# First steps of the second layer's tables moved from the merge stage into the attention outputs ahead of it

## The chip, the cores and the metric

The kernel runs on the 8 NeuronCores of one Trainium2 chip, all with the same program. Cores 0 to 3 take one sequence of 2048 latent tokens each, cores 4 to 7 four prompts of 256 tokens each, laid out in the same 2048 token slots. Nothing is exchanged between cores, so each core's time stands alone. The metric is the device time of the slowest core, in microseconds (us). PE is TensorE, DVE VectorE, ACT ScalarE, POOL GpSimd and SP SyncE, which here only issues DMAs.

## The reference, cut to what matters

Two layers, each with a diagonal state-space branch (S5), a gated linear attention branch (GLA), a merge of the two and an output projection:

```python
a_bar = jnp.exp(lam * dt)                       # per layer and direction: the S5 tables
b_bar = ((a_bar - 1.0) / lam)[..., None] * b_c  # are made from these two alone
...
y_a = y_a * jax.nn.silu(gate_a)
y_b, gla_s = gla_branch(q, k, v, g_low, p, gla0)   # ends in a head-wise rmsnorm of the outputs
y_b = y_b * jax.nn.silu(gate_b)
merged = jax.nn.sigmoid(m_a) * (y_a @ p['w_pa']) + jax.nn.sigmoid(m_b) * (y_b @ p['w_pb'])
x = x + gate * (merged @ p['w_o'])
```

The S5 recurrence is computed in blocks of 16 tokens, which needs tables of powers of `a_bar` (0 to 16) times `b_bar` or times `C`. They depend on weights only, so layer 1's can be made at any time in layer 0.

## The kernel before, in words

The program is written by hand for each engine: every engine has its own list of instructions in a fixed order, and semaphores tie the lists together. A stage is one function per engine (`pe_...`, `dve_...`, `act_...`). Where two pieces of work are to run beside each other, the second is a Python generator and the first calls `step` on it at chosen points, so each `yield` is a possible cut. Nothing is reordered later. What matters here lies in layer 0, in this order:

- **Attention outputs**, `pe_out`, `dve_out`, `act_out`. They run over 8 items (2 heads by 4 tiles of 512 tokens) for the first pair of heads (c = 0), then for the second pair (c = 1). For an item i PE makes the scores of item i+1, the norm sum of item i-1 and the output sums of item i. DVE multiplies the scores of item i+1 by a causal mask (`Pm`) and then does `scaled(i-1)`, two operations on `ors` and `yb`. ACT squares the sums of item i (`osq`) and takes the root of item i-1 as Ln and Exp (`orl`, `ors`). The sums of item i wait for `scaled(i-2)`, the norm sum of item i for its square.
- **Merge**, `pe_merge`, `act_merge`, `dve_merge`: 64 tiles q = 0 to 63. In tiles 0 to 31 (part 0) PE does 8 matmuls of `hT` and 4 of `ya`, ACT a Sigmoid, DVE one multiplication into `mg`. In tiles 32 to 63 (part 1) `yb` takes the place of `ya` and DVE has two operations, through `tAb`. PSUM holds two tiles, so PE's tile q waits for DVE's first operation of tile q-2. Beside it run layer 1's tables: `dve_tables(1)`, `act_tables(1)`, `pe_tables(1)`, stepped every third tile.
- **Output projection**, `pe_wo`, `dve_wo`, `act_wo`: four tiles of 512 tokens, with 64 matmuls each into `ps`, added by DVE into `xo`, which SP loads (`sp_xo`); the loads of tiles 1 to 3 go where the tables' work space was, and wait in `tables_end` until all stores of tables have landed.

`dve_tables` starts with a chain of small operations: the exponents `lrd`, `th`, then `ang` and `mag` (4 operations), a shift of `ang`, four operations that bring the angles into range (`dve_range`), then, after ACT's Exp and Sin, the powers `apw`, 13 small operations to `zoh`, and 12 to `bbar` (two directions by 6). Copies to bf16 (`bbb`, `Cb`, `Dd`) follow. The rest, the bulk, is 16 products (`BtT` and `GTc`, 8 rounds of each), each in three pieces of two operations on 128x1024. PE transposes and multiplies them in 16 chunks, ACT copies the results out, SP stores them. ACT's part of the first chain is an Exp of `ldt`, an Exp of `mag` and a Sin (`sc`); Sin is in another function table than Exp and Ln, and Sigmoid in a third.

POOL issues all loads of weight blocks into a ring of 7 buffers (`pool_w`), each when the block seven before it has been used, and also computes `AA`, powers of the decay, in `pool_tables`, which waits for `apw`:

```python
pool_w("m0", l, 0)
if l == 0:
    pool_wgu(1)
    pool_tables(1)
pool_w("wo", l, 3)
```

So before the change the loads behind the merge's first two blocks stand behind `apw` in POOL's list. `p0` and `m0` are the two blocks that 8 tiles of part 0 need together; there are 4 pairs in each part.

## Time and profile before

| | us |
|---|---|
| median of 3 runs | 1579.44 |
| lowest, highest | 1572.81, 1658.0 |
| the profiled execution's own time | 1581.1 |
| its span on its slowest core (7) | 1580.1 |
| spans of the 8 cores | 1563.6 to 1580.1 |

| engine | busy us | share of the span |
|---|---|---|
| PE | 1159.3 | 73% |
| DVE | 992.8 | 63% |
| ACT | 638.9 | 40% |
| POOL | 112.7 | 7% |

The spans start at the first instruction; times in rows are counted from there. The two dies' median spans are 1568.7 and 1573.7 us with mean granted clocks of 0.833 and 0.832. On core 7 the second pair's outputs run from about 565 to 599 us, layer 0's merge from 599 to 840, the projection and the next layer's norm from 840 to 938.

### The profile page before, as it was taken

The page shows a single profiled execution, that of the slowest core. Times are in us where ns is not written, and L with a number is a line of the kernel's source. Part 1 is how long each engine was busy: PE and PEld are TensorE (multiplying, and loading weights), DVE is VectorE, ACT ScalarE, POOL GpSimd, SP SyncE. Part 2 cuts the span into 40 slices and gives each one's busy share as a digit, 9 for nine tenths or more (in the row PEclk, how much of TensorE's full clock was granted, in tenths as well). Part 3 has the DMA queues.
Part 4 walks back from the last instruction along what each step waited for, and adds up shares of the span by engine and source line. Part 5 has one row for each costly group of instructions (what it writes and reads, how often), then busy time and mean ns, then how long its engine had stood idle before and what let it go on. Part 6 is the DMA issues. An engine that isn't in the chain of part 4 may idle for free.

```text
span 1580.1 us, 21004 instructions; the slowest of 8 cores (1563.6 to 1580.1 us)
## 1 busy us (share of the span) xinstructions
PE 1159.3 (73%) x7648; PEld 632.1 (40%) x7648; DVE 992.8 (63%) x1461; ACT 638.9 (40%) x1077; POOL 112.7 (7%) x175
## 2 busy tenths in 40 slices
PE   0234387918877687699888848945877678999995
PEld 0022285415434453244343328413444454444442
DVE  5989926893444664599994832985554564235555
ACT  2328313344656654133332452344556564222222
POOL 2025000020000002000000000000000000000000
PEclk9855589958988557799999979977999656999997
DMA  9828689392110100556657879311120300339214
GB/s 168 174 36 127 123 196 167 40 131 64 24 17 18 28 11 19 64 90 130 100 88 119 253 165 139 74 14 61 24 34 15 51 21 1 40 58 234 29 54 160
DMA packets 171316, 132.68 MB, mean 84 GB/s; under 512 B 52624, under 2 KB 145360, under 8 KB 170960
## 3 DMA queue, kind: packets, MB, share of 16 engines
q0 software_dynamic: 86560, 41.00, 22.9%
q1 hardware_dynamic: 84656, 90.34, 22.7%
q8 instruction: 63, 1.03, 0.3%
q14 instruction: 37, 0.30, 0.1%
HBM read 132.76 MB, written 39.55 MB: 109 GB/s over the span
## 4 chain that ended last, share of the span: by engine, by line
PE 54%; DVE 25%; ACT 9%; issue 7%; DMA 4%; POOL 0%; SPq 0%; DVEq 0%; ACTq 0%; POOLq 0%
PE ps L1680 10%; PE ps L1163 7%; PE ps L1682 5%; PE ps L1740 4%; PE ps L1302 4%; PE ps L1014 4%; PE ps L1295 3%; PE ps L705 2%; PE ps L1242 2%; DVE p L834 2%; DVE p L829 2%; PE ps L1517 1%; PE ps L1556 1%; DVE p L832 1%; PE ps L1069 1%
## 5 line engine op out<-in xcount | busy, mean ns | idle before, releaser
L1680 PE MATMUL ps<-hT,wbf 128*128 128x512 bf16 x1024 | 251.1, 390 | 35.7 <-DVE tAb L1713 13.4
L1695 ACT ACTIVATE sg<-ps 128x512 f32<-128x512 f32 x128 | 76.3, 597 | 281.4 <-PE ps L1682 274.8
L1680 PEld LDWEIGHTS ps<-hT,wbf 128*128 128x128 bf16 x1024 | 99.0, 100 | 169.1 <-issue 63.9
L1740 PE MATMUL ps<-mg,wbf 128*128 128x512 bf16 x512 | 117.3, 392 | 13.2 <-DVE xo L1760 8.9
L1163 PE MATMUL ps<-hT,wbf 128*128 128x512 bf16 x512 | 111.0, 379 | 2.6 <-issue 2.6
L1709 DVE TENSOR_TENSOR mg<-sg,ps 128x512 bf16<-128x512 f32 x64 | 43.8, 685 | 97.9 <-ACT sg L1695 97.1
L460 POOL DMA_DIRECT2D wbf<-w_in x42 | 37.1, 886 | 812.5 <-PE ps L1682 323.2
L1740 PEld LDWEIGHTS ps<-mg,wbf 128*128 128x128 bf16 x512 | 51.1, 100 | 78.5 <-issue 22.5
L705 PE MATMUL ps<-sq,onesD 128*128 128x512 bf16 x96 | 32.9, 493 | 66.1 <-ACT sq L700 66.0
L1163 PEld LDWEIGHTS ps<-hT,wbf 128*128 128x128 bf16 x512 | 49.8, 98 | 62.9 <-issue 3.0
L1713 DVE TENSOR_TENSOR tAb<-sg,ps 128x512 f32<-128x512 f32 x64 | 43.9, 686 | 47.6 <-ACT sg L1695 46.0
L1295 PE MATMUL ps<-hT,wbf 128*128 128x512 bf16 x256 | 73.1, 437 | 0.0
L1682 PE MATMUL ps<-ya,wbf 128*128 128x512 bf16 x256 | 69.9, 398 | 0.0
L1302 PE MATMUL ps<-wbf,hT 128*128 128x256 bf16 x512 | 62.3, 276 | 10.4 <-ACT VT L1371 10.4
L1403 DVE TENSOR_TENSOR_SCAN CS<-maskc,LSP 128x512 f32<-128x512 bf16 x32 | 37.4, 1211 | 51.3 <-ACT LSP L1369 51.3
L1014 PE MATMUL ps<-wbf,hT 128*128 128x256 bf16 x512 | 59.8, 282 | 10.7 <-ACT hT L724 9.8
L1682 PE MATMUL ps<-yb,wbf 128*128 128x512 bf16 x256 | 65.7, 379 | 0.0
L1760 DVE SCALAR_TENSOR_TENSOR xo<-ps,gate_l,xo 128x512 f32<-128x512 f32 x64 | 45.5, 747 | 31.4 <-PE ps L1740 30.9
L1014 PEld LDWEIGHTS ps<-wbf,hT 128*128 128x128 bf16 x512 | 57.8, 146 | 13.3 <-issue 11.6
L1197 PE MATMUL ps<-Tz,Ut 128*128 128x256 bf16 x128 | 22.0, 301 | 55.8 <-ACT Eb L1150 54.6
L1302 PEld LDWEIGHTS ps<-wbf,hT 128*128 128x128 bf16 x512 | 48.8, 99 | 22.0 <-issue 13.8
L1410 DVE TENSOR_TENSOR QE<-ps,LSP 128x512 bf16<-128x512 f32 x32 | 20.8, 692 | 57.2 <-ACT LSP L1375 57.2
(226 smaller groups left out, 2187.4 us busy)
## 6 DMA issues: line engine op xcount, KB each, us to landing
wbf<-w_in POOLq DMA_DIRECT2D x32, 512.0 KB, 10.0
wbf<-w_mod POOLq DMA_DIRECT2D x24, 512.0 KB, 16.4
xt<-x SPq DMA_DIRECT2D x4, 2048.0 KB, 40.0
tb_gt<-GTc SPq DMA_DIRECT2D x16, 512.0 KB, 4.3
tb_bt<-stg SPq DMA_DIRECT2D x32, 256.0 KB, 3.7
Bt<-tb_bt SPq DMA_DIRECT2D x2, 4096.0 KB, 17.6
GT<-tb_gt SPq DMA_DIRECT2D x16, 512.0 KB, 5.7
xo<-x SPq DMA_DIRECT2D x4, 2048.0 KB, 21.0
```

The source lines that it names most:

```text
L705: mm = pe.i.matmul(PS[bank][:], onesD[:], sq[:, c * 512:(c + 1) * 512], start=(c == 0), stop=(c == 7))
L1014: mm = pe.i.matmul(PS[s % 8][:, wb * 256:(wb + 1) * 256], V(hT, 8 * T, kt * T + s, [[16, 128]]), wv[wb][:, kt, :], start=(kt == 0), stop=( ...
L1163: mm = pe.i.matmul(PS[q % 8][:], wv[:, kt, (oc % 2) * 128:(oc % 2 + 1) * 128], hTs(kt, tt * 512, 512), start=(kt == 0), stop=(kt == 7))
L1295: mm = pe.i.matmul(PS[bank][:], wv[:, kt, :], hTs(kt, tt * 512, 512), start=(kt == 0), stop=(kt == 7))
L1302: mm = pe.i.matmul(PS[5][:, ni * 256:(ni + 1) * 256], hTs(kt, (n + ni) * 128, 128), wv[:, kt, :], start=(kt == 0), stop=(kt == 7))
L1680: pe.i.matmul(b1[:], wm[:, kt, oc2 * 128:(oc2 + 1) * 128], hTs(kt, tt * 512, 512), start=(kt == 0), stop=(kt == 7))
L1682: mm = pe.i.matmul(b2[:], wp[:, kt, oc2 * 128:(oc2 + 1) * 128], src[:, kt * T + tt * 512: kt * T + (tt + 1) * 512], start=(kt == 0), stop= ...
L1695: s_ma.inc(act.i.activation(SG[q % 2][:], PS[(q % 2) * 2][:], AF.Sigmoid), l, part, b, oc2, tt)
L1709: s_mv.inc(dve.on(dve.i.tensor_tensor(mg[:, o:o + 512], SG[q % 2][:], ps2[:], ALU.mult), s_ma, l, part, b, oc2, tt), l, part, b, oc2, tt)
L1713: s_mv.inc(dve.on(dve.i.tensor_tensor(tAb[:], SG[q % 2][:], ps2[:], ALU.mult), s_ma, l, part, b, oc2, tt), l, part, b, oc2, tt)
L1740: mm = pe.i.matmul(PS[q % 6][:], wv[oc // 2][:, kt, (oc % 2) * 128:(oc % 2 + 1) * 128], mg[:, kt * T + tt * 512: kt * T + (tt + 1) * 512], ...
L1760: s_wov.inc(dve.on(dve.i.scalar_tensor_tensor(xs, PS[q % 6][:], gate_l[:, oc:oc + 1], xs, ALU.mult, ALU.add), s_wom, l, tt, oc), l, tt, oc)
```

## The change

`among_gla` gives layer 1's table tiles other addresses, so that the first chain's tiles lie where nothing of the second pair's outputs does. The two generators are made before the outputs, handed to `act_out(0, 1)` and `dve_out(0, 1)`, and taken on by the merge. SP loads the five parameters once the first pair's outputs are done. DVE does its chain up to `bbar` in pieces between the items, ACT its Exp at item 1, its Exp and Sin at item 4. In the merge a table piece stands in 7 of 8 tiles, one piece each, in place of three in every three; PE's and ACT's chunks come after pieces 2, 8, 11, 14 and so on up to 53. POOL issues three more pairs' and a single block's loads (to `p0`, block 3) ahead of `AA`.

```diff
@@ sp_tab_params
-            sp.wait_ge(s_ov, 0, 1, 1, NTT - 1)
-            sp.wait_ge(s_om, 0, 1, 1, NTT - 1)
+            sp.wait_ge(s_ov, 0, 0, 1, NTT - 1)
+            sp.wait_ge(s_om, 0, 0, 1, NTT - 1)
@@ dve_tables
-        dve_range(s_tv, (l, "rr"), t.tA[:], t.tB[:], t.ang[:])
+        for _ in dve_range_steps(s_tv, (l, "rr"), t.tA[:], t.tB[:], t.ang[:]):
+            yield
...
+        if l == 1:
+            yield "prelude"
+            dve.wait_ge(s_ov, 0, 1, 1, NTT - 1)
+            dve.wait_ge(s_om, 0, 1, 1, NTT - 1)
@@ act_tables
-            act.wait_ge(s_ov, 0, 1, 1, NTT - 1)
-            act.wait_ge(s_om, 0, 1, 1, NTT - 1)
+            act.wait_ge(s_om, 0, 0, 1, NTT - 1)
+            act.wait_ge(s_lgv, 0, 1, 1, NTT - 1, "KE")
@@ act_out
+            if tab is not None and i in (1, 4):
+                step(tab)
             act.wait_ge(s_om, l, c, *ITEMS[i])
@@ dve_out
+        pieces = [0, 2, 2, 2, 0, 2, 1, 2]
...
+            if tab is not None:
+                step(tab, pieces[i])
         scaled(NI - 1)
+        if tab is not None:
+            while next(tab) != "prelude":
+                pass
@@ merge
+    def pieces_at(q):
+        return (q + 1) * 7 // 8
+    FOLLOW = [2, 3, 4] + [6 * (n // 2) + 8 + 3 * (n % 2) for n in range(16)]
+    def follow_at(q):
+        return sum(1 for f in FOLLOW if pieces_at(q - 1) < f <= pieces_at(q))
@@ pe_merge, act_merge
-                if q % 3 == 0:
-                    step(tab)
+                step(tab, follow_at(q))
@@ dve_merge
-                if q % 3 == 0:
-                    whole = False
-                for _ in range(1 if q % 3 < 2 else 20):
-                    if not whole:
-                        whole = next(tab, "slot") == "slot"
+                for _ in range(pieces_at(q) - pieces_at(q - 1)):
+                    while next(tab, "") in ("slot", "fill"):
+                        pass
@@ prog_pool
-            pool_w("m0", l, 0)
+            pool_w("p0", l, 3)
```

On DVE, in the second pair's outputs, between the scaling of one item and the masks of the next (`ors` and `yb` are the scaling, `Pm` the masks). Before:

```order
L1616 SCALAR_TENSOR_TENSOR ors_241<-ps,vecs_72,ors_241 128x512 [waits o_a]
L1617 TENSOR_TENSOR yb<-yb,ors_241 128x512 [waits o_w]
L1610 TENSOR_TENSOR Pm_226<-ps,mask_57 128x512 [waits o_mm,sc_mm]
L1610 TENSOR_TENSOR Pm_227<-ps,mask_57 128x512 [waits sc_mm]
L1616 SCALAR_TENSOR_TENSOR ors_242<-ps,vecs_72,ors_242 128x512 [waits o_a]
```

After, at items 1 and 2:

```order
L1666 TENSOR_TENSOR yb<-yb,ors_243 128x512 [waits o_w]
L826 TENSOR_TENSOR lrd_145<-lam_141,ldt_142 128x32 [waits tab_a]
L826 TENSOR_TENSOR th_144<-lam_141,ldt_142 128x32
L832 TENSOR_TENSOR ang_146<-th_144,kk 128x272 [waits tab_v]
L833 TENSOR_TENSOR mag_148<-lrd_145,kk 128x272
L832 TENSOR_TENSOR ang_146<-th_144,kk 128x272
L833 TENSOR_TENSOR mag_148<-lrd_145,kk 128x272
L835 TENSOR_SCALAR ang_146<-ang_146 128x2x272 [waits tab_v]
L1659 TENSOR_TENSOR Pm_228<-ps,mask_57 128x512 [waits tab_v,o_mm,sc_mm]
L1659 TENSOR_TENSOR Pm_229<-ps,mask_57 128x512 [waits sc_mm]
L1665 SCALAR_TENSOR_TENSOR ors_244<-ps,vecs_72,ors_244 128x512 [waits o_a]
```

Seven table operations now stand ahead of the masks and of the next item's scaling; in the later gaps stand 2 (item 2), 2 (item 3), 15 (item 5: `apw` and `zoh`), 2 (item 6) and 4 (item 7), and 6 behind the last item.

On ACT, in the same outputs, at item 4. After (before, the two table rows stand in the merge):

```order
L1627 ACTIVATE ors_244<-orl 128x512 [waits o_v,o_a]
L941 ACTIVATE mag_148<-mag_148 128x544 [waits o_a,tab_v]
L942 ACTIVATE sc_147<-tB_150 128x1088
L1644 ACTIVATE osq_240<-ps 128x512 [waits o_mm]
L1622 ACTIVATE orl<-ps,eps_t 128x512 [waits on_mm]
L1627 ACTIVATE ors_243<-orl 128x512 [waits o_v,o_a]
```

The Exp and the Sin stand between item 3's root and item 4's square, and wait for DVE's range steps of item 3.

On POOL, ahead of layer 1's `AA` (`wbf` are the ring's buffers). Before:

```order
L460 DMA wbf_47<-w_pa 128x4x256 [waits gl_mm]
L460 DMA wbf_48<-w_in 128x8x256 [waits qkv_mm]
L466 DMA wgu<-gla_wg_up 16x2x256 [waits lg_mm]
L508 COPY AA_139<-apw_147 128x2x16 [waits par2_1,tab_v]
L508 COPY AA_139<-apw_147 128x2x16
```

After:

```order
L496 DMA wbf_48<-w_in 128x8x256 [waits qkv_mm]
L496 DMA wbf_49<-w_pa 128x4x256 [waits qkv_mm]
L496 DMA wbf_50<-w_in 128x8x256 [waits qkv_mm]
L496 DMA wbf_44<-w_pa 128x4x256 [waits qkv_mm]
L496 DMA wbf_45<-w_in 128x8x256 [waits qkv_mm]
L496 DMA wbf_46<-w_pa 128x4x256 [waits qkv_mm]
L502 DMA wgu<-gla_wg_up 16x2x256 [waits lg_mm]
L544 COPY AA_139<-apw_138 128x2x16 [waits par2_1,tab_v]
```

Five loads that stood behind `AA` now stand ahead of it, and wait only for projections of q, k and v.

## Rows read from the trace of the kernel before

**Rows 1.** Stages: start:end us, busy (count) PE, PEld, DVE, ACT, POOL; clock, DMA, GB/s.

```profile
565.00:599.00 34.00, 28.18 (x201) 19.50 (x201) 22.74 (x35) 17.13 (x28) 0.00 (x0) 0.50 0.02 5
725.00:823.00 98.00, 84.59 (x464) 39.60 (x463) 94.93 (x105) 32.60 (x63) 6.12 (x8) 1.00 0.69 113
```

**Rows 2.** Timeline of PE, merge opening: start, busy, work [idle before <- releaser].

```profile
639.87 3.57 PE L1680 MATMUL ps<-hT,wbf 128*128 128x512 bf16 x8 [8.97 <-DMA wbf<-w_in]
```

**Rows 3.** Timeline of POOL, first operation of AA.

```profile
621.58 0.40 POOL L508 COPY AA<-apw 128x32 f32<-128x32 f32 x2 [116.08 <-DVE apw L801]
```

**Rows 4.** Short stretches of the first chain in the merge, columns as in Rows 1.

```profile
608.15:611.10 2.95, 2.25 (x12) 0.85 (x10) 2.78 (x8) 2.41 (x3) 0.00 (x0) 1.00 0.03 6
611.70:615.50 3.80, 3.80 (x19) 1.76 (x18) 3.48 (x6) 0.60 (x1) 0.00 (x0) 1.00 0.00 0
616.90:620.00 3.10, 2.14 (x10) 0.78 (x8) 0.00 (x0) 3.06 (x4) 0.00 (x0) 1.00 0.00 0
620.05:621.50 1.45, 0.00 (x0) 0.00 (x0) 1.36 (x2) 1.44 (x2) 0.00 (x0) 1.00 0.00 0
629.40:631.90 2.50, 1.49 (x7) 0.49 (x5) 2.18 (x14) 0.60 (x1) 2.50 (x4) 1.00 0.36 42
650.87:652.48 1.61, 0.00 (x0) 0.00 (x0) 1.59 (x4) 0.00 (x0) 0.00 (x0) 0.96 0.00 0
```

**Rows 5.** Timeline of ACT, the table load ahead of Sin.

```profile
617.58 1.28 ACT L896 ACT_TABLE_LOAD   x1
```

**Rows 6.** Timeline of PE in the second pair's outputs, one item.

```profile
582.25 1.03 PE L1550 MATMUL ps<-QE,SH 64*128 64x128 bf16 x8
585.69 1.03 PE L1550 MATMUL ps<-QE,SH 64*128 64x128 bf16 x8
```

**Rows 7.** Timeline of DVE in the same outputs, an item, and the last.

```profile
583.74 0.75 DVE L1616 SCALAR_TENSOR_TENSOR ors<-ps,vecs,ors 128x512 f32<-128x512 f32 x1 [0.77 <-ACT ors L1581]
597.33 0.75 DVE L1616 SCALAR_TENSOR_TENSOR ors<-ps,vecs,ors 128x512 f32<-128x512 f32 x1 [1.88 <-ACT ors L1581]
```

**Rows 8.** Timeline of ACT in the same outputs, square of item 4.

```profile
584.35 0.60 ACT L1596 ACTIVATE osq<-ps 128x512 bf16<-128x512 f32 x1 [0.64 <-PE ps L1556]
```

**Rows 9.** DMA issues, 597 to 607 us: KB, us from issue to landing.

```profile
Dcol<-s_d SPq DMA_DIRECT2D x1, 16.0 KB, 2.9
```

**Rows 10.** Timeline of DVE in the merge, tiles of part 0, part 1 and the last.

```profile
606.56 0.69 DVE L1709 TENSOR_TENSOR mg<-sg,ps 128x512 bf16<-128x512 f32 x1 [7.67 <-ACT sg L1695]
679.07 0.67 DVE L1709 TENSOR_TENSOR mg<-sg,ps 128x512 bf16<-128x512 f32 x1
688.10 0.68 DVE L1709 TENSOR_TENSOR mg<-sg,ps 128x512 bf16<-128x512 f32 x1
731.39 0.69 DVE L1713 TENSOR_TENSOR tAb<-sg,ps 128x512 f32<-128x512 f32 x1 [0.17 <-DVE GTc L836]
753.97 0.69 DVE L1713 TENSOR_TENSOR tAb<-sg,ps 128x512 f32<-128x512 f32 x1 [0.17 <-DVE GTc L836]
837.93 0.69 DVE L1713 TENSOR_TENSOR tAb<-sg,ps 128x512 f32<-128x512 f32 x1 [1.18 <-ACT sg L1695]
```

**Rows 11.** Timeline of PE, the merge's end and the projection's start.

```profile
827.75 0.61 PE L947 MATMUL ps<-ident_b,BtT 128*128 128x128 bf16 x8
829.20 1.90 PE L1680 MATMUL ps<-hT,wbf 128*128 128x512 bf16 x8
831.80 1.89 PE L1680 MATMUL ps<-hT,wbf 128*128 128x512 bf16 x8
840.45 25.82 PE L1740 MATMUL ps<-mg,wbf 128*128 128x512 bf16 x112 [1.94 <-ACT Kb L915]
```

**Rows 12.** Timelines of ACT, DVE and PE in the projection.

```profile
850.55 2.00 ACT L700 ACTIVATE sq<-xo 128x1024 bf16<-128x1024 f32 x2 [10.83 <-DMA tb_a<-AA]
867.64 4.49 DVE L763 TENSOR_TENSOR xo<-xo,pet 128x2048 f32<-128x2048 f32 x2 [10.94 <-DMA xo<-x]
873.13 5.82 PE L1740 MATMUL ps<-mg,wbf 128*128 128x512 bf16 x16 [6.87 <-DVE xo L1760]
```

More of the change, by code:

```diff
@@ L193, in __init__ @@
         def __init__(self, start, tag):
+            if tag == "_1":
+                return self.among_gla(tag)
+            self.q1 = self.q2 = None
             r = Region(start)
@@ L229, in __init__, with among_gla @@
             self.p3 = b("p3", 512, F32)
+        def among_gla(self, tag):
+            W = 4 * 16 * NK
+            b = lambda n, c, dt: r(n + tag, c, dt)
+            r = Region(158080)
+            self.Ddg, self.zoh = b("Ddg", 512, F32), b("zoh", 64, F32)
+            r = Region(169120)
+            self.Bc, self.Cc, self.bbar = b("Bc", 512, F32), b("Cc", 512, F32), b("bbar", 1024, F32)
+            r = Region(201888)
+            self.apw, self.AA, self.p3 = b("apw", W, F32), b("AA", 256, F32), b("p3", 512, F32)
+            self.lam, self.ldt, self.Dcol = b("lam", 64, F32), b("ldt", 32, F32), b("Dcol", 32, F32)
+            self.th, self.lrd = b("th", 32, F32), b("lrd", 32, F32)
+            assert r.top <= 210080
+            r = Region(119168)
+            self.ang, self.sc, self.mag = b("ang", W, F32), b("sc", W, F32), b("mag", W // 2, F32)
+            assert r.top <= 131488
+            r = Region(139680)
+            self.tA, self.tB = b("tA", W, F32), b("tB", W, F32)
+            self.q1, self.q2 = b("q1", 256, F32), b("q2", 256, F32)
+            assert r.top <= 151936
+            r = Region(160928)
+            self.Kb = [b("Kb%d" % i, 1920, BF16) for i in range(2)]
+            assert r.top <= 169120
+            r = Region(177312)
+            self.BtT = [b("BtT%d" % i, 2048, BF16) for i in range(2)]
+            self.GTc = [b("GTc%d" % i, 2048, BF16) for i in range(2)]
+            self.p1, self.p2 = b("p1", 1024, F32), b("p2", 1024, F32)
+            assert r.top <= 201888
+            r = Region(210080)
+            self.K0, self.Dd, self.bbb, self.Cb = b("K0", 512, BF16), b("Dd", 512, F32), b("bbb", 1024, BF16), b("Cb", 512, BF16)
+            self.stg = [b("stg%d" % i, 1024, BF16) for i in range(2)]
     TAB = [Tab(tab0_start, "_0"), Tab(tab1_start, "_1")]
@@ L1696, in act_merge, with dve_merge @@
             if l == 0:
-                if q % 3 == 0:
-                    step(tab)
-        drain(tab)
-    def dve_merge(l):
-        tab = dve_tables(1) if l == 0 else iter(())
+                step(tab, follow_at(q))
+        if l == 0:
+            drain(tab)
+    def dve_merge(l, tab):
         s_mv.inc(dve.on(dve.i.tensor_copy(gate_l[:], modv[:, 16:24]), s_mod, l, "gate"), l, "gate")
@@ L1715, in dve_merge @@
             if l == 0:
[L1716 to L1721 removed]
+                for _ in range(pieces_at(q) - pieces_at(q - 1)):
+                    while next(tab, "") in ("slot", "fill"):
+                        pass
+        if l == 0:
+            drain(tab)
         if l == 0:
```

42 lines of the change are left out of this document (24 added, 18 removed).

## The prediction

> **What bounds the kernel now.** I cut the span into stages first. The span of core 7 is 1580.1 us and its execution's own time 1581.1, so 1.0 lies around the span; the sum below is against this execution, which is 1.7 us above the median of 1579.44.
>
> The view by stage shows two stages that matter. From 725 to 823, well inside layer 0's merge, DVE is busy 94.93 of 98.00 us and PE 84.59: DVE sets the pace with table pieces and tiles, PE is close behind, at the full clock of 2.4 GHz. From 565 to 599, the second pair's outputs, PE is busy 28.18 of 34.00 and DVE 22.74, and the granted clock is 0.50, which is 1.2 GHz [rows 1]. There DVE has room, but little for each item.
>
> Then the timelines of the merge's opening. PE waits 8.97 us for weights [rows 2]. The weights are late because POOL stood 116.08 us before `AA`, waiting for DVE's `apw` [rows 3], with their loads behind it. So the first chain of the tables, with little work in it, opens the merge with stalls of all engines: DVE's operations of tiles 0 and 16 start at 606.56 and 679.07, 4.53 us a tile. In the steady part tiles of part 0 come every (688.10 - 679.07) / 3 = 3.01 us, those of part 1 every (753.97 - 731.39) / 6 = 3.76 [rows 10].
>
> **The change, part by part.** I rebuild three stretches.
>
> *Outputs of the second pair.* An item takes 585.69 - 582.25 = 3.44 us, PE back to back [rows 6]. DVE idles 0.77 us of it, ahead of the scaling [rows 7]. PE's sums of item 3 start about 0.5 us after `scaled(1)` is done, so 0.77 and 0.5 are the room. The pieces cost, from the same operations in the merge: exponents, angles and shift 2.95 less one tile operation of 0.60, 2.35 us; range steps 3.80, near half each at items 2 and 3; `apw` 1.45; `zoh` 2.50 [rows 4].
> Item 1: 2.35 - 0.77 - 0.5, +1.1 us on PE. Item 2: 1.65 more against 0.77, +2.0 in all. Item 3: 2.15 more; the angles are ready for ACT at about 586.3. ACT then needs 3.06 for Exp, a table load and Sin [rows 4], and squares item 4 at 589.4, where it did at 584.35 [rows 8]: +5.1. Going back to Ln needs a second load of 1.28 [rows 5] behind the square, which leaves the root 5.6 late. From there `scaled(4)` is 5.6 late, `apw` and `zoh` add 3.95 behind it against 0.77, and the last sums are 8.5 late. Item 7's four `bbar` operations (about 1.9) fit into the 1.88 us that DVE idles before the last scaling [rows 7], and the six behind it (2.7) into the 7.67 us before the first tile [rows 10]. If that cover were gone they would cost 2.7 on the path. **+8.5 us**; from below, if DVE's and ACT's delays overlap fully, +5 (ACT's alone); from above, the sum of what exceeds the room in each gap, 1.6 + 0.9 + 1.4 + 4.3 + 3.2, +11.4.
> The wait for parameters moves too. The release is `scaled` of the first pair's last item, at 568.5; four issues under half a us apart and the last one's landing, 2.9 us [rows 9], make 573.4, just where ACT comes to its Exp at item 1. Nothing is queued behind on SP but table stores that are not due. I take 0; a later landing goes one for one onto the square of item 1, above a quarter of a us.
>
> *Merge.* PE's price of a tile is 831.80 - 829.20 = 2.60 and of a chunk 829.20 - 827.75 = 1.45 [rows 11]. A piece on DVE is 3.01 - 0.60 = 2.41, a tile operation 0.60 in part 0; in part 1 the pair is 3.76 - 2.43 = 1.33. I keep the merge's start at 599.27 and count the 8.5 separately.
> Tiles 1 to 8 are DVE's: the first tile operation as before at 606.56; tile 1 at 608.0, then `bbb` to `Dd`, 1.61 [rows 4], and seven pieces with 0.6 each and `K0` (0.7): tile 7 is at 627.6, tile 8 at 631.3. PE's tile 9 starts at 628.4.
> Tiles 9 to 31 are PE's: 23 x 2.60 + 7 chunks x 1.45 = 70.0, an average of 3.04 against DVE's 0.60 + 7/8 x 2.41 = 2.71. Tile 32 starts on PE at 698.4 and DVE takes it at 701.9.
> Tiles 32 to 53 are DVE's: 22 x 1.33 + 19 x 2.43 = 75.4 (PE would need 3.0 a tile), so tile 54 is at 777.3 and the pieces end with it. PE's tile 56 starts at 778.1, and 8 tiles and 2 chunks, of which none stands behind tile 63 any more, bring tile 63's DVE operation to 778.1 + 7 x 2.60 + 2.9 + 3.5 = 802.7, where it was at 837.93 [rows 10]. The projection starts 1.7 us behind it, where it was 2.5 behind [rows 11]: 36.0 earlier. A chunk beside a tile without a piece leaves each engine waiting now and then; I take off 2. **-34 us.** The bounds: PE alone, 64 tiles, 16 chunks, `K0` and the slow first tile, is 193 us, which would be -45; and if only the stalls of the opening went and the tiles kept their 3.01 and 3.76, tile 16 would come at 631.3 + 8 x 3.01 = 655.4 in place of 679.07 [rows 10], which is -24.
> POOL now issues five loads of 512 KB beside the projections of q, k and v. The nearest stretch, from 565 on, has a DMA share of 0.02 [rows 1], so I take 0; at the worst the 2.5 MB would hold up the start of the second pair's states by a us or two.
>
> *Projection.* PE runs ahead of DVE by 14 of the 64 groups of 8 matmuls, 25.82 us, and then waits 6.87 for the second tile of `xo`; its next 16 matmuls take 5.82, where at the full clock 16 take 3.46. DVE had waited 10.94 for that load, which was issued only at 850.5 when all table stores had landed; ACT's row with its wait on `tb_a` ends at the same time [rows 11, 12]. The last chunk now comes after tile 60, 7.8 us before PE is through, and the stores land 7.5 to 13 us earlier, counted from the projection's start. PE needs `xo` 27.2 - 20.3 = 6.9 us earlier. So the stall goes and with it the slow matmuls: 6.87 + 2.36, **-9 us**. From above 0, if DMA is what bounds it: next late is then the same load. The rest of the projection, norm by norm, follows PE and keeps its length.
>
> Sum: +8.5 - 34 - 9 = -34.5, 1581.1 - 34.5 = 1546.6. I say **1546 us**, 2.2% below. Layer 1 has no tables and stays; POOL's other order does nothing there.
>
> **One rule of the notes.** The load's row is 1.28 us and the Sin behind it starts 1.30 after it [rows 5, 4]: nothing is added to it in this trace. The Trainium skill, page "ScalarE: Activation LUTs", section "What ACT_TABLE_LOAD costs", puts a drain of about 1.38 us beside each load of 1283 ns, 2.66 in all. By it the two switches in the outputs would take 2.8 us more, and the time would be 1549; the trace decides here, and disagrees.
>
> **The rivals.**
> *The projection keeps its stall.* DMA's queues are full from 840 on, and the load of 2 MB took 17 us (850.5 to 867.6). If issuing it earlier only makes it share the engines with stores and weights longer, the 9 us shrink to 0 to 4: gain 26 to 30, 1551 to 1555. For it speaks the load's duration, against it that in the merge the share is 0.69 [rows 1], with room where the load would now begin. Chance 0.20.
> *The pieces fit worse.* In the outputs every gap's excess is paid (11.4), or in the merge PE and DVE miss each other at each piece-less tile and chunk, (0.6 us x 16). Either takes 3 to 10 off: gain 24 to 31, 1550 to 1557. For it speaks that two engines with loads of 3.04 and 2.71 behind a buffer of two tiles seldom reach the larger one's average. Chance 0.20.
> *The outputs hide more.* If the delays overlap and the merge comes to within 2 us of its average, gain 38 to 41, 1540 to 1543. Chance 0.08.
> *Slower.* The merge's price of 2.60 holds at the full clock. If PE's shorter waits, spread over all tiles, took the clock to 1.2 GHz, a tile would cost twice, 5.2. From 14 such tiles on (14 x 2.6 = 36) the change is slower; with all 64, 130 us slower. Before, tiles with 0.8 to 0.9 us of waiting each kept the clock at 1.00 through 98 us [rows 1], and the new merge waits less. Chance 0.02.
> *The change does not do what it says:* the lists show the chain ahead of the merge on DVE and ACT and five loads ahead of `AA`, so only a wait in it could keep it from running there, above all the parameters. If they came 20 us late, the gain would shrink to 15: 1566. Chance 0.02.
>
> **How the numbers follow.** The forecast, 1543 to 1549, has 0.48; the rivals 0.20, 0.20, 0.08, 0.02 and 0.02. The line of 2%, which is about what a measurement of this kernel can tell from no change, lies at 1549 against the profiled execution and 1548 against the median, a few us above my number. Faster by over 2%: the forecast nearly whole and the case below it, 0.53; slower 0.02; within 2% the rest, 0.45. The range takes the cases around the forecast and the median's own spread of a few us: 1537 to 1560.
>
> **What would show it.** Right: in the outputs PE waits once for about 4 us for ACT's square and DVE's table rows fill its gaps; POOL's `AA` runs there, and no weight wait is in the merge; DVE's first tile operation to its last take about 196 us; `xo` waits go from the projection and its 112 matmuls run on. Wrong: parameters landing behind ACT's item 1, tiles of part 0 slower than 3.1 us or of part 1 slower than 3.5, DVE waiting for `xo` still, or a granted clock below 1.00 in the merge.

## The result, and the profile after

The changed kernel takes 1553.04 us, the median of 4 runs (1550.47 to 1554.32), against 1579.44. The ratio is 0.984 with an interval of 0.982 to 0.987: 1.6% faster, some 25 us, where 34.5 were forecast. It lies in the range and inside the 2% that count as no change, though the interval leaves no doubt of a gain. Every median given here is over executions in the chip's fast state, without those of a second, slower state such as the 1658.0 us in the table of the time before; the kernel before, run again beside the experiments, then has 1576.9 to 1577.9. The profiled execution took 1551.88, its span is 1550.8, and its slowest core is now 2; before it was 7. The page's first part (busy us, share, instructions), of core 2:

```profile
PE 1128.4 (73%) x7553; PEld 629.6 (41%) x7648; DVE 993.2 (64%) x1461; ACT 634.7 (41%) x1074; POOL 117.9 (8%) x175
```

DVE is as busy as before. PE's 1128.4 can't be set against the 1159.3 of core 7 before, since 95 of core 2's 7648 matmul records are missing. On the four cores whose records are complete in both traces (1, 3, 5 and 7) PE is busy 11 us less in the mean (1143.0 after 1154.1) for the same work, as fewer matmuls ran at the lower clock.

The view by core (span, mean granted clock): in these two executions core 7 won 37.7 us (from 1580.1), core 2 only 23.6 (from 1574.4).

```profile
core 2: 1550.8 us, clock 0.837
...
core 7: 1542.4 us, clock 0.835
```

So I cut the three stages of the forecast on every core. **Outs** runs from DVE's last operation on `yb` for the first pair to the merge's first matmul, **merge** to the projection's first, **proj** to the next layer's first. Mean of 8 cores, with the lowest and highest:

| | outs | merge | proj |
|---|---|---|---|
| before | 31.4 | 239.8 (238.6 to 241.5) | 92.5 (88.3 to 98.0) |
| after | 40.0 | 211.3 (207.8 to 214.0) | 87.5 (86.8 to 88.9) |
| difference | +8.5 | -28.5 | -5.0 |
| forecast, on core 7 | +8.5 | -34 | -9 |

The three give -25.0. The mean of the cores' spans, over all executions compared here, falls from 1568.4 (28 of them) to 1544.3 (9 of the changed kernel), -24.1. What lies outside the three stages differs from execution to execution and has no part in the change. On core 7 it was 7.7 us shorter in the profiled execution after than in the one before: 4.5 ahead of the outputs and 3.2 behind the projection.

*Outputs.* The stage view (columns as in [rows 1]) and then the timelines of PE, ACT and POOL on core 7:

```profile
562.00:602.00 40.00, 26.98 (x194) 18.49 (x191) 33.06 (x65) 20.32 (x30) 8.89 (x28) 0.50 0.07 17
725.00:823.00 98.00, 83.83 (x440) 39.24 (x441) 79.53 (x93) 30.69 (x59) 7.00 (x8) 0.97 0.55 103
```

```profile
585.40 0.58 PE L1579 MATMUL ps<-osq,onesH 128*128 128x512 bf16 x1 [2.74 <-ACT osq L1644]
...
596.57 1.01 PE L1596 MATMUL ps<-QE,SH 64*128 64x128 bf16 x8 [3.60 <-DVE yb L1666]
...
581.71 0.66 ACT L941 ACTIVATE mag<-mag 128x544 f32<-128x544 f32 x1 [1.17 <-DVE tB L793]
582.37 1.28 ACT L942 ACT_TABLE_LOAD   x1
583.66 1.11 ACT L942 ACTIVATE sc<-tB 128x1088 f32<-128x1088 f32 x1
584.68 0.58 ACT L1644 ACTIVATE osq<-ps 128x512 bf16<-128x512 f32 x1
585.28 1.28 ACT L1622 ACT_TABLE_LOAD   x1
...
590.84 0.43 POOL L544 COPY AA<-apw 128x32 f32<-128x32 f32 x2 [81.88 <-DVE apw L843]
```

The square of item 4 is late behind Exp, load and Sin, and PE waits 2.74 us for it; two items on, the scaling is late behind `apw` and `zoh`, 3.60. DVE is busy 33.06 of 40.00 us, where it had 22.74 of 34.00 [rows 1]. POOL's `AA` runs here, 30 us earlier than in [rows 3], and no core's merge waits for weights any more.

*Merge.* The tiles keep their forecast pace. Counted from the merge's start, the sum put DVE's first operation of tiles 8, 32 and 54 at 32.0, 102.6 and 178.0 us, and on core 3 they come at 31.3, 102.9 and 179.4. But one stall is new, on all 8 cores, 3.4 to 9.7 us for ACT, around tiles 36 to 38. On core 7, timelines of ACT, DVE and PE, then of SP:

```profile
726.77 1.07 ACT L955 COPY stg<-ps 128x512 bf16<-128x512 bf16 x2 [9.71 <-DMA tb_bt<-stg]
...
729.25 0.69 DVE L1777 TENSOR_TENSOR tAb<-sg,ps 128x512 f32<-128x512 f32 x1 [5.95 <-ACT sg L1760]
...
730.08 3.42 PE L1745 MATMUL ps<-hT,wbf 128*128 128x512 bf16 x8 [7.00 <-DVE tAb L1777]
...
735.65 1.90 PE L1745 MATMUL ps<-hT,wbf 128*128 128x512 bf16 x8
...
701.97 0.61 SPq L683 DMA_DIRECT2D xo<-x  x1
702.67 0.60 SPq L594 DMA_DIRECT2D tb_gt<-GTc  x1
703.36 12.68 SPq L589 DMA_DIRECT2D tb_bt<-stg  x2
```

ACT copies a chunk's result into one of two staging buffers `stg`, and may do so once the store of the chunk two before has landed. It waits 9.71 us for that, with the Sigmoid of the next tile behind it, so DVE waits, so PE; and PE's next 8 matmuls take 3.42 in place of 1.90. The granted clock of 725 to 823 is 0.97, where it was 1.00. SP had the chunk's stores behind the load of `xo`'s first tile in its list, and that load waits for the merge's tile 31. A short wait of ACT is hidden: on core 3 it is 3.38 us, no wait of PE near it is longer than 0.97, and the merge is 207.8.

Core 2's merge of 213.5 is long for another reason in the main. The store makes PE wait 1.92 us there, but earlier, in the 128 small matmuls of `K0`, PE stands still for 2.18 us behind the 96th:

```profile
621.49 0.56 PE L980 MATMUL ps<-Cb,bbb 64*16 64x16 bf16 x32 [2.18 <-issue]
```

This pause is taken up at the end of the account.

*Projection.* Timelines of PE and SP on core 7:

```profile
817.16 27.79 PE L1803 MATMUL ps<-mg,wbf 128*128 128x512 bf16 x128 [2.34 <-DVE mg L1778]
...
811.42 6.93 SPq L683 DMA_DIRECT2D xo<-x  x3
```

SP issues the three loads ahead of the projection's first matmul, where it was 10 us behind it [rows 12], and PE runs 128 matmuls on without the 6.87 us of [rows 12]. On cores 2 and 3 the same 128 take 1.6 to 1.7 us longer, as the first eight behind the wait of 2.34 run at the lower clock.

### The profile page after: what moved, and what is told of

Same layout as the page of the kernel before. It is cut to its first block, busy times and chain, and to the rows that moved or that the text cites. A ratio compares the mean times of both kernels' runs of the same rounds, so it can differ in the third digit from the quotient of the medians.

```text
span 1550.8 us, 20906 instructions; the slowest of 8 cores (1536.8 to 1550.8 us)
## 1 busy us (share of the span) xinstructions
PE 1128.4 (73%) x7553; PEld 629.6 (41%) x7648; DVE 993.2 (64%) x1461; ACT 634.7 (41%) x1074; POOL 117.9 (8%) x175
## 3 DMA queue, kind: packets, MB, share of 16 engines
q8 instruction: 63, 1.03, 0.3%
## 4 chain that ended last, share of the span: by engine, by line
PE 55%; DVE 24%; ACT 9%; issue 8%; DMA 2%; another core or an unknown queue 0%; DVEq 0%; SPq 0%; ACTq 0%
PE ps L1745 11%; PE ps L1209 7%; PE ps L1803 6%; PE ps L1747 5%; PE ps L1060 4%; PE ps L1348 4%; PE ps L1341 4%; PE ps L741 2%; PE ps L1288 2%; DVE p L876 2%; DVE p L871 1%; PE ps L1115 1%; DVE E L1189 1%; DVE T L1160 1%; DVE T L1158 1%
## 5 line engine op out<-in xcount | busy, mean ns | idle before, releaser
L1745 PE MATMUL ps<-hT,wbf 128*128 128x512 bf16 x995 | 242.0, 385 | 24.1 <-DVE tAb L1777 10.5
L1209 PE MATMUL ps<-hT,wbf 128*128 128x512 bf16 x500 | 110.0, 379 | 2.6 <-issue 1.9
L496 POOL DMA_DIRECT2D wbf<-w_in x42 | 37.1, 888 | 821.1 <-PE ps L1747 336.4
L1803 PEld LDWEIGHTS ps<-mg,wbf 128*128 128x128 bf16 x512 | 50.6, 99 | 70.6 <-issue 13.1
L1341 PE MATMUL ps<-hT,wbf 128*128 128x512 bf16 x240 | 72.8, 454 | 2.8 <-issue 2.6
L1747 PE MATMUL ps<-ya,wbf 128*128 128x512 bf16 x254 | 66.6, 384 | 0.1
L1060 PEld LDWEIGHTS ps<-wbf,hT 128*128 128x128 bf16 x512 | 58.2, 146 | 13.1 <-issue 11.3
```

What stands on the lines that cost most here:

```text
L1060: mm = pe.i.matmul(PS[s % 8][:, wb * 256:(wb + 1) * 256], V(hT, 8 * T, kt * T + s, [[16, 128]]), wv[wb][:, kt, :], start=(kt == 0), stop=( ...
L1209: mm = pe.i.matmul(PS[q % 8][:], wv[:, kt, (oc % 2) * 128:(oc % 2 + 1) * 128], hTs(kt, tt * 512, 512), start=(kt == 0), stop=(kt == 7))
L1341: mm = pe.i.matmul(PS[bank][:], wv[:, kt, :], hTs(kt, tt * 512, 512), start=(kt == 0), stop=(kt == 7))
L1745: pe.i.matmul(b1[:], wm[:, kt, oc2 * 128:(oc2 + 1) * 128], hTs(kt, tt * 512, 512), start=(kt == 0), stop=(kt == 7))
L1747: mm = pe.i.matmul(b2[:], wp[:, kt, oc2 * 128:(oc2 + 1) * 128], src[:, kt * T + tt * 512: kt * T + (tt + 1) * 512], start=(kt == 0), stop= ...
L1803: mm = pe.i.matmul(PS[q % 6][:], wv[oc // 2][:, kt, (oc % 2) * 128:(oc % 2 + 1) * 128], mg[:, kt * T + tt * 512: kt * T + (tt + 1) * 512], ...
```

## The experiments

**The store behind a wait.** After, with SP's load of `xo`'s first tile one round of stores later in its list:

```diff
@@ prog_sp
-                step(tab, 12)
+                step(tab, 13)
                 sp_xo(l, 0)
```

> The changed kernel with one edit: SP issues the load of the projection's first tile (xo, 2 MB) one table chunk later, so the stores of round 3's first chunk stand ahead of it. Theory A (a store of a staging tile lands late because SP holds it behind that load, first in its own list, then in the DMA engines, and ACT stops in the merge until it has landed): ACT's waits on the staging store near tile 37, 3.4 to 9.7 us on the eight cores, go to 0 to 2; the merge takes 206 to 209 us on every core where it takes 208 to 214 now; the time falls by 4 to 7 us against the changed kernel, to about 1547. Theory B (the DMA engines are simply full there, whatever the order): the wait moves to the next chunk with about the same length and the time stays within 2 us of 1553.

Measured: 1548.27 us, the median of three runs, ratio to before 0.9815 (0.9795 to 0.9836), 4.8 us below the changed kernel. ACT's wait is gone from all 8 cores. The merge is 209.6 in the mean: 207.8 to 208.5 on five cores, and 212.0 to 212.3, outside the forecast's range, on three that have the pause in `K0`. SP on core 7:

```profile
701.83 0.36 SPq L589 DMA_DIRECT2D tb_bt<-stg  x1
706.76 0.62 SPq L683 DMA_DIRECT2D xo<-x  x1
713.66 0.36 SPq L589 DMA_DIRECT2D tb_bt<-stg  x1
```

The store leaves ahead of the load now. How long it takes to land is in the view of DMA issues (KB, us from issue to landing), first for the changed kernel's store of 703.36, then for this kernel's of 701.83:

```profile
tb_bt<-stg SPq DMA_DIRECT2D x1, 256.0 KB, 23.3
...
tb_bt<-stg SPq DMA_DIRECT2D x1, 256.0 KB, 2.6
```

In the changed kernel ACT had copied this chunk by 696.96, so SP's list held the store back for 6.4 us, and the DMA engines, with the 2 MB ahead of it, for some 21 more.

Part of the gain is taken back in the projection: 88.7 us in the mean, where it was 87.5. On 7 of 8 cores the eight matmuls behind the wait of 2.34 us now run at the lower clock, on core 0 for instance (29.47 for 125 records, where core 7 had 27.79 for 128):

```profile
816.18 29.47 PE L1803 MATMUL ps<-mg,wbf 128*128 128x512 bf16 x125 [2.34 <-DVE mg L1778]
```

The cores' mean span falls by 1.1 us only (1544.3 to 1543.2). The reverse, one round earlier (`step(tab, 11)`), tells whether it is the place in the list or the traffic:

> The changed kernel with SP's load of xo's first tile one chunk's stores earlier in its list, the reverse of the first experiment. The load itself goes out at the same time, since it waits for the merge's tile 31 either way; only one more chunk's stores stand behind it. Theory A (the wait of ACT for a landed store comes from SP's list, where stores stand behind a wait for tile 31): the wait grows by up to a chunk's distance, 5 to 8 us, on all cores, some of it hidden by the second staging buffer; the merge 216 to 222 us, median 1557 to 1561. Rival B (the 2 MB of xo on the DMA engines is what holds the store up, wherever the stores stand in the list): the wait stays at 3 to 10 us and the median at 1553.

Measured: 1562.37, ratio 0.990 (0.987 to 0.993), 9 us above the changed kernel; merge 220.2 in the mean, and ACT waits 10.5 to 13.1 us on every core. Core 7's ACT, and SP with the load at the same moment as before (702.64 against 701.97):

```profile
719.45 1.07 ACT L955 COPY stg<-ps 128x512 bf16<-128x512 bf16 x2 [10.95 <-DMA tb_bt<-stg]
...
702.64 0.62 SPq L683 DMA_DIRECT2D xo<-x  x1
703.35 0.60 SPq L589 DMA_DIRECT2D tb_bt<-stg  x1
...
tb_bt<-stg SPq DMA_DIRECT2D x1, 256.0 KB, 16.0
```

The load goes out at the same time, one more round stands behind it, and the stall is longer: the place in SP's list decides. The three positions 11, 12 and 13 give merges of 220.2, 211.3 and 209.6 us. But what the place does is to put the store behind the load, and the longer part of the delay is then the landing beside it. Here the list held the store of 703.35 back for 15 us (its copy ended at 688.40) and it took 16.0 to land (the last row). With a landing of 2.6 us it would have been there at 706.0, and ACT came to need its buffer at 708.5; in the changed kernel it would have been 706.0 against 717.1. So by this estimate the time in the list alone would have stopped ACT in neither kernel, and rival B is right about what holds the store up and wrong that the place doesn't matter. In the kernel with position 13 the store of 713.66 still takes 16.9 us to land, but its buffer is not needed sooner.

**POOL's order alone.** Before, with the five loads ahead of `AA`:

```diff
@@ prog_pool
-            pool_w("m0", l, 0)
+            pool_w("p0", l, 3)
```

> The kernel before with the one edit on GpSimd alone: loads of weights up to the fourth block of part 0 stand ahead of the row decays. Theory A (weights behind POOL's wait are one of several stalls of the opening): the 8.97 us wait for weights in the merge and the slow clock behind it go, 9 to 12 us off the time, and the waits for Sin and for Dd stay. Theory B (they cover each other: the tables' first chain would have held the merge as long): under 3 us off. Theory C (the loads, which now run beside the projections of q, k and v, cost what they give): no change, with a longer stage ahead of the outputs.

Measured: 1564.9, ratio 0.992 (0.989 to 0.995), some 12 us below before. Merge 227.9 in the mean. The chain is then what is left in the merge's opening, on core 7 on DVE and PE:

```profile
615.64 1.36 DVE L801 TENSOR_TENSOR apw<-sc,mag 128x544 f32<-128x544 f32 x2 [3.94 <-ACT sc L896]
...
636.63 1.78 PE L934 MATMUL ps<-Cb,bbb 64*16 64x16 bf16 x128 [4.98 <-DVE Dd L851]
```

And the other way round, the changed kernel without that line:

```diff
@@ prog_pool
-            pool_w("p0", l, 3)
+            pool_w("m0", l, 0)
```

> The changed kernel with POOL's five loads of weight blocks behind AA again, as in the kernel before. Theory A (once the first chain is ahead of the merge, AA comes in the outputs, at 591 to 601 us, so the loads are issued by 601 where the merge needs its third block at about 631): no wait for weights on PE in the merge, 1553 within 2 us. Rival B (the order on POOL gives a part of the gain by itself, the weights then being earlier than AA's 10 us on POOL allow): waits for weights return, merge 3 to 14 us longer, 1556 to 1566; the kernel before with the new order on POOL alone had gained 11.3.

Measured: 1553.54, ratio 0.984 (0.978 to 0.989), and merge 211.3, the same as with the edit. POOL on core 7:

```profile
591.00 0.43 POOL L544 COPY AA<-apw 128x32 f32<-128x32 f32 x2 [89.91 <-DVE apw L843]
...
600.77 0.85 POOL L496 DMA_DIRECT2D wbf<-w_pa  x1
```

So the same line is worth 12 us alone and nothing beside the moved chain: once `apw` comes at 590, the loads leave from 601 on, soon enough. Two edits took away one wait.

**A piece in every tile.** The changed kernel with one piece in each tile in place of 7 in 8 (and SP's load one round later again, at 14, since the rounds come sooner):

```diff
@@ merge
-        return (q + 1) * 7 // 8
+        return max(q, 0)
```

> The changed kernel with a table piece in every tile of the merge in place of 7 in 8, and the load of the first xo tile behind the stores of round 3's second chunk, which falls at the same tile as in the run with one chunk later. Theory A (the merge is a sum of DVE's work and PE's work, and where the pieces stand matters little once they start at tile 1): the same time as the run with one chunk later, within 2 us; tiles of part 1 take 3.76 us up to tile 48 and 2.6 after. Theory B (the 7 in 8 is itself the gain, as the steady tiles get shorter): 8 to 12 us slower than that run.

Measured: 1549.13, ratio 0.982 (0.980 to 0.984), merge 208.9, next to the 1548.27 and 209.6 of the first experiment (three cores wait 4.6 to 5.3 us for weights ahead of the projection in place of 2.34). A piece in 7 of 8 tiles is worth nothing against one in each. The kernel before, too, did one piece in each tile once the chain was through, so this kernel is close to the old spacing beside the moved chain, and it keeps the whole gain: the gain is the chain's. A coarser spacing:

```diff
@@ merge
-        return (q + 1) * 7 // 8
+        return 3 * (q // 3 + 1) if q >= 0 else 0
```

> The changed kernel with the old spacing in the merge: three table pieces in every third tile in place of one in 7 of 8 tiles; the chain in the outputs, POOL's order and the chunks' places after given pieces stay. This prices the spacing alone. Theory A (with the forecast's two bounds: only the stalls of the opening go, and the tiles keep 3.01 and 3.76 us, about 24 of the 34 us): the merge is about 10 us longer than the changed kernel's, median 1560 to 1564. Rival B (PE's two tiles of buffer already smoothed the lumps, and the spacing is worth nothing, as one piece in every tile against 7 in 8 was worth nothing): 1553 within 2 us.

Its expectation calls this the old spacing, and that was wrong: the kernel before did one piece in each of three tiles, up to a whole product, and only its chunks came every third tile. This kernel does all three pieces in one tile. Measured: 1641.31, ratio 1.040 (1.037 to 1.043), so both theories miss it by some 80 us. Core 4, timelines of PE and DVE, and a stretch:

```profile
708.39 3.46 PE L1745 MATMUL ps<-hT,wbf 128*128 128x512 bf16 x8 [2.94 <-DVE mg L1773]
...
713.49 0.69 DVE L1773 TENSOR_TENSOR mg<-sg,ps 128x512 bf16<-128x512 f32 x1 [4.65 <-ACT sg L1760]
```

```profile
723.00:752.00 29.00, 23.11 (x109) 10.25 (x108) 18.11 (x18) 7.24 (x14) 0.00 (x0) 0.85 0.17 22
```

The engines take turns. Beside six operations of 1.22 us on DVE, PE runs out of free buffers and waits 2.94, its next tile runs at the lower clock (3.46 for 8 matmuls, clock 0.85 in the stretch), and DVE, with its lump done, waits 4.65 for that tile. Three tiles take 13.9 us (the copies of two chunks start at 699.45 and 713.36) where the old kernel took 9.0 [rows 10]. The merge is 299.2 us in the mean, 88 longer than the changed kernel's, and about a quarter of it is something else, the wait for a store behind the load of `xo`, larger than anywhere before. ACT and PE, core 4:

```profile
780.80 1.07 ACT L955 COPY stg<-ps 128x512 bf16<-128x512 bf16 x2 [26.15 <-DMA tb_bt<-stg]
...
784.11 3.57 PE L1745 MATMUL ps<-hT,wbf 128*128 128x512 bf16 x8 [23.56 <-DVE mg L1773]
```

On the eight cores ACT waits 22.2 to 29.3 us and PE 19.6 to 26.7. The rest comes with the three pieces in one tile; whether one piece a tile or 7 in 8 is free.

**The projection's loads.** The changed kernel, with the three loads of `xo` held back until the projection has begun:

```diff
@@ prog_sp
+            if l == 0:
+                sp.wait_ge(s_wom, 0, 0, 4)
             for tt in range(1, NTT):
                 sp_xo(l, tt)
```

> The changed kernel, but the loads of the second to fourth xo tiles are held until the fifth group of matmuls of the projection is done, some 9 us after its start, where the kernel before issued them 8 to 10 us after it. Theory A (the earlier landing of the stores is worth time in the projection only because these loads are issued earlier): the projection up to the next layer's first matmul grows from 87 us to 88 to 97, differently by core, as before the change; the time grows by 3 to 9 us. Theory B (the projection's stall came from elsewhere, from stores or weights in the DMA engines): within 2 us of the changed kernel.

Measured: 1558.44, ratio 0.989 (0.986 to 0.991), 5.4 us above the changed kernel. The projection is 87.8 to 97.0, 92.3 in the mean, as before (92.5). On core 2, PE, DVE and SP:

```profile
851.46 6.23 PE L1803 MATMUL ps<-mg,wbf 128*128 128x512 bf16 x16 [6.98 <-DVE xo L1823]
...
845.96 4.49 DVE L805 TENSOR_TENSOR xo<-xo,pet 128x2048 f32<-128x2048 f32 x2 [11.05 <-DMA xo<-x]
...
829.52 9.28 SPq L683 DMA_DIRECT2D xo<-x  x3
```

This is the stall of [rows 12] again. The forecast's cause is confirmed: issued earlier, the load is in time, and the rival by which it only shares the DMA engines longer falls. But on core 0 of this kernel PE waits 1.03 us at this place, as it does at the later tiles, and in the kernel before core 0 had a short wait too:

```profile
865.75 3.61 PE L1740 MATMUL ps<-mg,wbf 128*128 128x512 bf16 x16 [1.89 <-DVE xo L1760]
```

**The chain in the outputs.** Spread otherwise: `apw` alone at item 5, `zoh` at item 6, all of `bbar` behind the last item.

```diff
@@ dve_out
-        pieces = [0, 2, 2, 2, 0, 2, 1, 2]
+        pieces = [0, 2, 2, 2, 0, 1, 1, 0]
```

> The changed kernel with the table pieces in the second pair's outputs spread otherwise on DVE: apw behind item 5 as the only piece there, the 13 operations to zoh behind item 6, all ten bbar operations behind the last item; ACT and POOL unchanged. Theory A (what a gap's pieces exceed its room by is paid on PE in full): item 5 held 3.95 us of table work, 15 operations, against 0.77 of room, now 1.45 and then 2.5 in two gaps, so one room more is used, and the four bbar operations behind item 7 move to the end of the outputs: the outputs come from 39.96 to 36 to 38 us, the merge keeps its length, and the median falls 2 to 3 us below 1553, to about 1550.5. Rival B (the outputs' 8.5 us are ACT's alone, its table loads and the late square, and DVE's later pieces lie beside them): the outputs stay at 39.96 and the median at 1553.

Measured: 1550.02, ratio 0.9815 (0.977 to 0.986). The outputs are 37.1 us on all cores (37.07 to 37.25), 2.8 shorter, the merge 211.5 as before the edit, and on core 7 PE's waits for the late scalings shrink:

```profile
595.51 1.01 PE L1596 MATMUL ps<-QE,SH 64*128 64x128 bf16 x8 [0.72 <-DVE yb L1666]
```

Then the Sin behind the outputs, and all that hangs on it:

```diff
@@ act_out
-            if tab is not None and i in (1, 4):
+            if tab is not None and i == 1:
...
+        if tab is not None:
+            step(tab)
@@ dve_out
-        pieces = [0, 2, 2, 2, 0, 2, 1, 2]
+        pieces = [0, 2, 2, 2, 0, 0, 0, 0]
```

> The changed kernel with a shorter chain in the second pair's outputs: DVE does the exponents, angles and range steps at items 1 to 3 as before, but ACT's Exp and Sin of the tables (with both loads of function tables) come behind the last root instead of at item 4, and apw, zoh and bbar come on DVE behind the last scaling. Theory A (of the 8.5 us that the outputs grew, about 2.2 lie ahead of item 4's late square and 6.3 at it and behind it, the 2.74 and 3.60 us of waits on PE): outputs at 33.5 to 34.5 us; the chain's rest, some 11 us of ACT and DVE in a row, runs beside the merge's first tiles, where DVE idled 7 us, so the merge grows by 2 to 5: the median falls by 1 to 4, to about 1550. Rival B (the rest of the chain at the merge's opening costs there what it cost in the outputs): merge 6 us longer, 1553. Rival C: it holds up the tables' bulk and with it the last chunk, merge 8 to 11 us longer, 1555 to 1558.

Measured: 1551.44, ratio 0.983 (0.978 to 0.987). Outputs 34.6, 5.4 shorter; merge 217.1, 5.8 longer. The time lies between theory A and rival B, but the stages are as rival B has them: the rest of the chain costs at the merge's opening what it cost in the outputs, there with PE on core 1 waiting and at the lower clock:

```profile
610.46 3.39 PE L1747 MATMUL ps<-hT,wbf 128*128 128x512 bf16 x8 [4.09 <-DVE mg L1775]
```

With the load of `xo` one round later as well (`step(tab, 13)`):

> The previous kernel with one more edit, SP's load of the first tile of xo one chunk's stores later in its list. Theory A (the two edits act in different places, the outputs and tiles 36 to 38 of the merge): its gain is that of the previous one plus the 4.6 us that the later load had given by itself (1553.0 to 1548.4): about 1545.5. Rival B (the later the tables' bulk starts, the nearer is the old distance between the chunks' stores and tile 31, so the wait for a store has gone by itself in the previous kernel): no difference between the two.

Measured: 1550.09, ratio 0.982 (0.978 to 0.986). The store's wait is gone from all 8 cores, where the previous kernel had it on all 8, so rival B fails. The merge falls from 217.1 to 214.3, but the projection grows from 87.5 to 88.5 (seven cores start it at the lower clock in place of two), and the median falls by 1.4, not 4.6, so theory A fails too.

**The best of both.** `pieces = [0, 2, 2, 2, 0, 1, 1, 0]` and `step(tab, 13)`, beside the changed kernel once more:

> Two edits to the changed kernel together: in the outputs apw alone at item 5, zoh at item 6 and all of bbar behind the last item (by itself it brought the outputs from 39.96 to 37.1 us), and SP's load of xo's first tile one chunk's stores later (by itself it took the wait for a store out of the merge, on all cores, and 4.6 us off the median). Theory A (they act in different stages and on every core, so they add): outputs 37.1, merge near 208 to 212, median 1553 - 2.4 - 4.6 = 1546. Rival B (the metric is the slowest of eight cores, and what makes it slow by now lies elsewhere): 1548 to 1549.

> The changed kernel once more, unchanged, on the same chip and beside the same runs of the kernel before as the other three, so that their differences from it are read at one place. Every theory: 1551 to 1555, outputs 39.96 us, a wait for a landed store of 3 to 10 us in the merge of all cores; which core is the slowest differs from run to run.

Measured: 1546.65, ratio 0.982 (0.979 to 0.985), against 1552.10, ratio 0.984 (0.981 to 0.988), of the changed kernel. The stages are as expected, 37.1, 208.2 and 88.9, in sum 5.0 below the changed kernel's 40.0, 212.1 and 87.1; the mean span of the cores fell by 3.4 (1544.7 to 1541.2, the lowest of all kernels here). Whether the two gains add up on the slowest core stays open. Three of the five executions took 1546.6 us, as theory A has it, the others 1553.1 and 1555.9, so that their mean is 1549.8, nearer to rival B. In its profiled execution, the one of 1555.9, core 6 ended 12.7 us behind core 2, though it had entered the next layer 2.0 us ahead of it. The view by core, and the view by line of each of the two, from 900 us on (count, busy us, mean ns):

```profile
core 2: 1542.2 us, clock 0.833
...
core 6: 1554.9 us, clock 0.829
...
L1209 PE MATMUL ps<-hT,wbf 128*128 128x512 bf16 x256 | 55.4, 379 | 0.0
...
L1209 PE MATMUL ps<-hT,wbf 128*128 128x512 bf16 x250 | 66.7, 436 | 0.6 <-ACT bufB L1128 0.2
```

On core 6 (the last row) these matmuls of the next layer took 436 ns each in place of 379, 11.3 us in sum, with hardly a wait. From 900 to 1100 us the granted clock is 0.76 on core 6, and on core 7 (1552.7 us) too, and 0.86 on core 2. So what makes the slowest core slow lies here in another stage, in a granted clock that cores with the same program did not share. The differences between this kernel and the first experiment's (1548.27, another session) are inside the intervals.

## Why the prediction came out as it did

*Outputs, +8.5.* Right to a tenth: +8.5 on each core. The parts are near, but not to a tenth. Counted from the stage's start, the square of item 4 comes 4.8 us later than before (5.1 forecast); PE waits 1.4 us in all for the two scalings ahead of it (2.0) and 2.74 for the square itself (about 4). So the closeness of the sum is in part luck. The parameters were in time, and moving pieces apart (37.1) or away (34.6) moved the stage by about what the gaps' room gives. Adding each gap's excess over its own room, on an engine chain that never catches up, was the right way to count. The price of a table load was read well too: 1.28 us, with the Sin 1.29 behind the load's start and the root 1.29 behind the second load's. The drain beside each load that the Trainium skill states ("ScalarE: Activation LUTs", "What ACT_TABLE_LOAD costs") would have made the outputs 2.8 us longer than they are; this trace disagrees with it again.

*Merge, -34.* The step that failed. Its own sum puts the length at 241.2 - 34 = 207.2 us. Cores without a stall took 207.8, so PE's price of a tile and a chunk, the pieces' and the opening were right. Missing was SP. The sum walked through PE, DVE, ACT and POOL, and put the stores of the chunks in SP's list at nothing without a reason, though the diff brings the chunks forward against tile 31, and the load of `xo` stands between their stores and waits for tile 31. So a store went out late and behind 2 MB, and its buffer came free 3.4 to 9.7 us after ACT wanted it. The merges are 211.3 in the mean, 4.1 above the sum, of which core 2's pause in `K0` is 0.5. Taking the store out from behind the load gives a median of 1548.3, within 2.3 of the forecast.

*Projection, -9.* Mechanism right, size off; this term was mis-sized. The gain is 5.0 in the mean of the cores (92.5 to 87.5), and 11.1 on core 7, whose 98.0 was the longest of eight and which came down to 86.8. There the sum left out that the first matmuls, too, ran at the lower clock before (25.82 us for 112 in [rows 11], 24.33 on core 1). Elsewhere there was less to win: the first tile of the projection took 34.7 to 38.3 us on cores 2, 5, 6 and 7 and 28.7 to 30.9 on the other four. The rows of one core say how long a stall is there, not how long it is where the maximum will be taken. Holding the loads back cost 5.4.

*The slowest core.* The metric is the largest of eight spans, and which core gives it changes from execution to execution: over the 28 of the kernel before, each of the eight was it at least once. The forecast took all its gains off core 7 of one execution, where the projection was at its longest and the merge near it. In the profiled execution after, core 7 seems to bear the forecast out, 1580.1 - 34.5 = 1545.6 against 1542.4 measured, but that is luck: its three stages changed by +8.5 - 27.3 - 11.1 = -29.9, and 7.7 us came from stretches that the change doesn't touch. By the same sum core 2 would be at 1574.4 + 8.5 - (238.7 - 207.2) - (96.4 - 89) = 1544.0; it came at 1550.8, and its merge of 213.5 is 6.3 of the 6.8 between, the most of it the pause in `K0`. So no single cause makes the slowest core slow in every execution: here it was that pause on core 2, while core 0, next at 1546.9, had the store's wait of 9.0 us.

The prediction also takes POOL's five loads as 512 KB each, 2.5 MB. Three of them are of `w_pa`, half as large, so it is 1.8 MB; no term of the sum rests on it.

*The rivals.* The time is in the stretch that "the projection keeps its stall" and "the pieces fit worse" had in common (1551 to 1555), but neither happened: the stall went, and the pieces fit. It is a third thing with their price. The clock fell in the merge for one tile behind a stall (3.42 in place of 1.90), and not by itself.

*What each part was worth.* On the cores' mean, POOL's line alone gave 12 us (1568.4 to 1556.5). The chain takes 20 us out of the merge that is left (227.9 to the 207.8 of a core without a stall) and puts 8.5 into the outputs; without POOL's line it gives all of it. Of these 20 us (core 7 of the one kernel against core 3 of the other), 13 are won by tile 19, nothing between tiles 19 and 32, and 7 behind it, where the table pieces, begun sooner, end sooner. The projection adds 5.0, and the stalls that are left in the merge take 3.5 back. 12 + 11.5 + 5 - 3.5 is 25.0, measured 24.1.

What stays open: about 2 us of the median between the first experiment and the forecast. On cores 1, 5 and 7 of that kernel the merge is 212 and not 208, and there the block of `K0` has a pause (PE on core 7, then on core 2, without it):

```profile
614.62 1.37 PE L980 MATMUL ps<-Cb,bbb 64*16 64x16 bf16 x96 [0.16 <-DVE Dd L897]
617.90 0.56 PE L980 MATMUL ps<-Cb,bbb 64*16 64x16 bf16 x32 [1.91 <-issue]
618.39 3.29 PE L1745 MATMUL ps<-hT,wbf 128*128 128x512 bf16 x8
```

```profile
613.35 1.77 PE L980 MATMUL ps<-Cb,bbb 64*16 64x16 bf16 x128 [0.16 <-DVE Dd L897]
615.06 1.90 PE L1745 MATMUL ps<-hT,wbf 128*128 128x512 bf16 x8
```

In 1.91 us PE waits for nothing that the rows show, and the tile behind it runs at 1.2 GHz: 3.29 for its 8 matmuls. Together some 4 us, on 1 to 4 cores of the execution in each of the ten traces of kernels with the whole chain in the outputs (17 of 80 cores), and on none of the 32 cores of the other four traces. So it came with the change, and the forecast had no term for it. The DMA records point to the program's own code: a load of 16 KB in the queue of instructions starts 5.6 to 11.4 us ahead of the 97th of these matmuls on those ten traces' cores without a pause, but only 2.4 to 2.9 ahead on the 15 that stop there (two of the coarse spacing stop 25 matmuls later). On core 2 of the changed kernel it starts at 618.87, takes 1.17 us, and PE goes on at 621.49 (in the view of DMA queues, from 617 to 620 us: MB, share of 16 engines):

```profile
q8 instruction: 1, 0.02, 2.4%
```

Why that load is late on some cores, and whether the pause would go if it came sooner, no run tested.

## What to carry to other kernels

When work is brought forward, walk through every queue that carries its results away, SP's above all: for each DMA in its list ask what wait stands ahead of it, whether that wait moved along, and what large transfer goes out just before it. Take a gain apart into single edits before believing the parts, as one wait may be removed twice (12 us and 0 for the same line). And where the metric is the slowest of many cores, cut the stages on all of them: a stall seen on the slowest one may be that core's alone, and what replaces it is the next one's.
